# Second head's key tile in another PSUM bank, and GpSimd's products in the merge behind VectorE's low part

## The chip, the cores and the metric

The kernel runs on one core of a Trainium2 chip. The metric is the device time of one execution in microseconds. The kernel before was run three times: 4443.11, 4459.81 and 4470.95 us, median 4459.81 us.

## The reference, cut to what matters

One layer over 512 latent tokens and 256 context tokens, 2048 channels, all in fp32. A projection of the normalised and modulated input feeds multi-head latent attention (16 heads) and a Fourier branch; both are gated and merged; then comes a product-key retrieval over 16,384 experts. The part of the mixer that the change touches:

```python
k_c, v_c = _mla_kv(parts_c[0], parts_c[1], kv_norm_g[l], w_ukv[l], None)
k_x, v_x = _mla_kv(ckv_x, kr_x, kv_norm_g[l], w_ukv[l], rope)
q_x = _mla_q(cq_x, q_norm_g[l], w_uq[l], rope)

# _mixer_out
y_a = _attend_blocks(q, k, v).reshape(B, S, N_HEADS * V_DIM) @ w_o_mla
y_b = _fourier_mix(f) @ w_fourier
merged = jax.nn.sigmoid(ga) * y_a + jax.nn.sigmoid(gb) * y_b
return merged @ w_out
```

Beside it the modulation vectors `silu(c) @ w_mod` are computed. Those needed later are made in small portions beside other work, sixteen of them in the merge.

## The kernel before

**Products in three parts.** Each fp32 operand is split into a high part (ScalarE copies it to fp32r) and a low part (VectorE, or GpSimd, subtracts the high part from the original). `mm3` (L119) makes one product of three matmuls: high by high, high by low, low by high. A tile therefore passes from TensorE to ScalarE (high) to VectorE (low) before the next product can use it. The five engines each have their own program and meet at semaphores.

**PSUM.** Eight banks `pb[0]` to `pb[7]`, 512 columns each. `pp[k]` is the pair of banks 2k and 2k + 1. Scores are written to `pp[0]` and `pp[1]` in turn (768 columns), turned probabilities to `pp[3]`. In `attention_pair`, `B` is banks 4 and 5.

**The head pairs.** Sixteen heads are worked in eight pairs p, `attention_pair(p)` of TensorE at L2239. Ten projection tiles a pair are counted by `pj_done` (made), `pj_hi` and `pj_lo` (split): 0 the rotary query, 1 and 2 the queries, 3 the swapped rotary query, 4 and 5 the latent keys of the first and the second head (`key_part`, L2233), 6 the context keys of both, 7 to 9 the values (`value_rows`). Tiles 0 to 4 of pair p + 1 are made at the end of pair p, between its last turns, so that pair p ends with `key_part(p + 1, 0)` in bank 4 and `values(1)` in bank 5. ScalarE's `keep_out(h)` (L998) copies the output of head h from bank 4 + h and raises `o_set`. The next pair begins with a wait on `o_set`, then `key_part(p, 1)` in bank 5, the context keys in bank 4 (each tile n waits for `pj_lo` of tile n - 2), and `value_rows(0)` in bank 5, which waits for `pj_lo` of tile 5. After that come the scores, of which the first waits for `pj_lo` of tile 6 and each later one for the exponential two before it. The exponentials are ScalarE's (`weigh`, L1003).

**The merge.** Sixteen blocks m of 128 output channels, `merge(m, s, at)` of TensorE at L2360: 16 products of w_o with the attention output (48 matmuls into bank 1), a modulation sum `mod_sum` (L2157), 8 products of w_fourier with the Fourier output (24 matmuls into bank 0). Weights come by DMA into `wraw[1]` (w_o) and `wraw[0]` (w_fourier); ScalarE makes the high part (`w_split`, L876, L881), VectorE the low part (`w_split`, L1337, L1340), and `w_lo` counts the low parts: `w_lo` reaches 2m + NPX + 1 with the low part of w_o of block m (NPX is 49). VectorE's order in block m (`merge`, L1611) is: the reduction of the modulation product (`mod_reduce`, L1420), the first gated product from bank 1 (L1616), the low part of w_o of block m + 1, the second gated product from bank 0 (L1622), their sum (L1624), the low part of w_fourier of block m + 1.

**The modulation portions.** SyncE loads a [128, 16, 128] tile of `w_mod` into `mbuf` (`mod_unit`, L467) once the reduction before has been made; GpSimd multiplies it by `silu` in place (`unit`, L744, L746), VectorE reduces it (L1425), TensorE sums over the partitions (L2160). In the merge all sixteen use `mbuf[2]`, and GpSimd's loop at L767 waits for the load alone.

Of the kernel before, what the change touches and what calls it, by code (L numbers as in the profile page):

```python
# [29 lines left out]
D, T, TC = 2048, 512, 256  # L30
DC, TB, CB = D // P, T // P, TC // P
# [94 lines left out]
def layer_kernel(nc, a, out):  # L126
# [10 lines left out]
    with ctx:  # L137
# [250 lines left out]
        NPX = 49  # L388
# [334 lines left out]
        def _(pool):  # L723
# [33 lines left out]
            with pool.Fori(1, HEADS // 2) as p:  # L757
                pool.wait_ge(pw_hi, 2 * p + 1)
                for src, c0, c1 in q_parts:
# [4 lines left out]
                pool.wait_ge(pw_hi, 2 * p + 2)  # L764
                pool.tensor_tensor(pkl[:, :, :], praw_kv[:, :, :], pkh[:, :, :].bitcast(fp32),
                                   ALU.subtract).then_inc(pw_lo, 1)
            with pool.Fori(0, DC) as m:  # L767
                unit(2, 16 * m + 16)
            def inv_std(k, n):
                pool.wait_ge(var_set, n)  # L770
# [72 lines left out]
        def _(act):  # L843
# [106 lines left out]
            def tile_hi(p, n, dst, src):  # L950
                act.wait_ge(pj_done, 10 * p + n + 1)
                act.activation(dst, src, ACT.Copy).then_inc(pj_hi, 1)
# [32 lines left out]
            def attention_pair(p, last=False):  # L985
                B = (pb[4], pb[5])
                for h in range(2):
                    tile_hi(p, 4 + h, kTh[:, h, 0:T], B[h][:, :])
                tile_hi(p, 6, kTh[:, :, T:NKEY], B[0][:, :].rearrange("p (h t) -> p h t", h=2))

                def turned_hi(n):
                    act.wait_ge(p_turned, 8 * p + n + 1)
                    if n % 4 == 0 and (n > 0 or not isinstance(p, int) or p > 0):
                        act.wait_ge(pv_done, 2 * p + n // 4)
                    act.activation(pTh[:, :, P * (n % 4):P * (n % 4) + P],
                                   pp[3][:, 0:NKEY].rearrange("p (k t) -> p k t", k=KB), ACT.Copy).then_inc(pT_hi, 1)

                def keep_out(h):  # L998
                    act.wait_ge(pv_done, 2 * p + h + 1)
                    act.activation(oT[:, bass.ds(2 * p + h, 1), :].rearrange("p a t -> p (a t)"), pb[4 + h][:, :],  # L1000
                                   ACT.Copy).then_inc(o_set, 1)

                def weigh(n):  # L1003
                    act.wait_ge(nmx_set, 8 * p + n + 1)
                    if n >= 2 or not isinstance(p, int) or p > 0:
                        act.wait_ge(p_turned, 8 * p + n - 1)
                    act.activation(prob[n % 2][:, :], pp[n % 2][:, 0:NKEY], ACT.Exp, bias=nmx[:, n:n + 1], scale=SS,
                                   accum_out=rsum[:, n:n + 1]).then_inc(exp_done, 1)

                def turned_and_weigh(n):  # L1010
                    turned_hi(n)
                    weigh(n + 2)

                for n in range(6):
                    if n >= 2:
                        turned_hi(n - 2)
                    weigh(n)
                    if n in (1, 3, 5):
                        v = n // 2
                        tile_hi(p, 7 + v, vh[:, 2 * v:2 * v + 2, :, :],  # L1020
                                B[(7 + v) % 2][:, :].rearrange("p (b h d) -> p b h d", b=2, h=2))
                    if n == 2 and not last:
                        pair_split(p + 1, 0)
                act.wait_ge(pj_done, 10 * p + 10)
                if last:
                    act.wait_ge(dft_in, 32)
                    for w in range(2):
                        ins = act.activation(dth[:, w, :, :], dtraw[:, w, :, :], ACT.Copy)
                    ins.then_inc(dft_hi, 1)
                else:  # L1030
                    pair_split(p + 1, 1)
                turned_and_weigh(4)
                keep_out(0)
                if last:
                    turned_and_weigh(5)
                    f_high(0)
                    turned_hi(6)
                    g_high(0, 0)
                    turned_hi(7)
                    act.activation(dch[:, :, :, :], dcraw[:, :, :, :], ACT.Copy).then_inc(dft_hi, 1)  # L1040
                    g_high(0, 1)
                else:
                    queries(p + 1, lambda: turned_and_weigh(5), lambda: turned_hi(6), lambda: turned_hi(7))
                keep_out(1)
# [250 lines left out]
        def _(dve):  # L1295
# [180 lines left out]
            def tile_lo(p, n, dst, src, hi, more=None):  # L1476
                dve.wait_ge(pj_hi, 10 * p + n + 1)
                ins = dve.tensor_tensor(dst, src, hi.bitcast(fp32), ALU.subtract)
                if more is not None:
                    ins = more()  # L1480
                ins.then_inc(pj_lo, 1)
# [26 lines left out]
            def attention_pair(p, last=False):  # L1508
                B = (pb[4], pb[5])
                for h in range(2):  # L1510
                    tile_lo(p, 4 + h, kTl[:, h, 0:T], B[h][:, :], kTh[:, h, 0:T])
                tile_lo(p, 6, kTl[:, :, T:NKEY], B[0][:, :].rearrange("p (h t) -> p h t", h=2), kTh[:, :, T:NKEY])
                def row_max(n):
                    dve.wait_ge(s_done, 8 * p + n + 1)
                    dve.reduce_max(rmx[:, n:n + 1], pp[n % 2][:, 0:NKEY], AX.X).then_inc(mx_set, 1)
                    dve.wait_ge(mx_set, 8 * p + n + 1)
                    dve.tensor_scalar(nmx[:, n:n + 1], rmx[:, n:n + 1], -SS, None, ALU.mult).then_inc(nmx_set, 1)

                def normalise(n):
                    dve.wait_ge(exp_done, 8 * p + n + 1)  # L1520
                    dve.reciprocal(rinv[:, n:n + 1], rsum[:, n:n + 1]).then_inc(inv_set, 1)
                    dve.wait_ge(inv_set, 8 * p + n + 1)
                    dve.tensor_scalar(prob[n % 2][:, :], prob[n % 2][:, :], rinv[:, n:n + 1], None,
                                      ALU.mult).then_inc(prob_set, 1)

                def turned_lo(n):
                    dve.wait_ge(pT_hi, 8 * p + n + 1)
                    t = slice(P * (n % 4), P * (n % 4) + P)
                    dve.tensor_tensor(pTl[:, :, t], pp[3][:, 0:NKEY].rearrange("p (k t) -> p k t", k=KB),
                                      pTh[:, :, t].bitcast(fp32), ALU.subtract).then_inc(pT_lo, 1)  # L1530

                def lo_and_normalise(n):
                    turned_lo(n)
                    normalise(n + 2)

                for n in range(6):
                    row_max(n)
                    if n >= 1:
                        normalise(n - 1)
                    if n >= 2:  # L1540
                        turned_lo(n - 2)
                    if n in (1, 3, 5):
                        v = n // 2
                        tile_lo(p, 7 + v, vl[:, 2 * v:2 * v + 2, :, :],
                                B[(7 + v) % 2][:, :].rearrange("p (b h d) -> p b h d", b=2, h=2),
                                vh[:, 2 * v:2 * v + 2, :, :])
                row_max(6)
                normalise(5)
                row_max(7)
                lo_and_normalise(4)  # L1550
                if last:
                    dve.wait_ge(dft_hi, 1)
                    lo(dtl[:, 0, :, :], dtraw[:, 0, :, :], dth[:, 0, :, :]).then_inc(dft_split, 1)
                if last:
                    lo_and_normalise(5)
                    f_low(0)
                    turned_lo(6)
                    lo(dtl[:, 1, :, :], dtraw[:, 1, :, :], dth[:, 1, :, :]).then_inc(dft_split, 1)
                    g_low(0, 0)
                    turned_lo(7)  # L1560
                    g_low(0, 1)
                else:
                    queries(p + 1, lambda: lo_and_normalise(5), lambda: turned_lo(6), lambda: turned_lo(7))
# [465 lines left out]
            for n in range(2, NK):  # L2029
                run, half, pair, p = place(n)  # L2030
# [39 lines left out]
        def _(pe):  # L2070
# [162 lines left out]
            def key_part(p, h):  # L2233
                cols = slice(256 * h, 256 * h + NOPE)
                pe.wait_ge(pw_lo, 2 * p + 2)
                tile(p, 4 + h, T, lambda c: (pkh[:, c, cols], pkl[:, c, cols], ckvh[:, c, 0:T], ckvl[:, c, 0:T]),
                     pb[4 + h][:, :]).then_inc(pj_done, 1)

            def attention_pair(p, last=False):  # L2239
                B = (pb[4], pb[5])  # L2240
                if not isinstance(p, int) or p > 0:
                    pe.wait_ge(o_set, 2 * p)
                key_part(p, 1)
                for h in range(2):
                    cols = slice(256 * h, 256 * h + NOPE)
# [40 lines left out]
                def values(h):  # L2286
# [4 lines left out]
                                 k == 0, k == KB - 1)  # L2291
                    mm.then_inc(pv_done, 1)

                value_rows(0)
                pe.wait_ge(pj_lo, 10 * p + 7)
                scores(0)
# [319 lines left out]
```

## Time and profile before

| | us |
|---|---|
| three runs | 4443.11, 4459.81, 4470.95 |
| median | 4459.81 |
| profiled execution | 4460.83 |
| its span, first to last instruction | 4459.2 |
| TensorE busy in it | 4164.6 (93%) |
| VectorE busy | 2912.6 (65%) |
| ScalarE busy | 1387.9 (31%) |
| GpSimd busy | 1297.7 (29%) |

The profile is of one execution. Times in a timeline count from the span's first instruction. Durations of matmuls that follow each other overlap, so the time of a row of matmuls is read from their starts. An idle time stands with the instruction that ended it and the instruction that released it.

### The profile page before, as it was taken

The page shows a single profiled execution, that of the slowest core. Times are in us where ns is not written, and L with a number is a line of the kernel's source. Part 1 is how long each engine was busy: PE and PEld are TensorE (multiplying, and loading weights), DVE is VectorE, ACT ScalarE, POOL GpSimd, SP SyncE. Part 2 cuts the span into 40 slices and gives each one's busy share as a digit, 9 for nine tenths or more (in the row PEclk, how much of TensorE's full clock was granted, in tenths as well). Part 3 has the DMA queues.
Part 4 walks back from the last instruction along what each step waited for, and adds up shares of the span by engine and source line. Part 5 has one row for each costly group of instructions (what it writes and reads, how often), then busy time and mean ns, then how long its engine had stood idle before and what let it go on. Part 6 is the DMA issues. An engine that isn't in the chain of part 4 may idle for free.

```text
span 4459.2 us, 55963 instructions
## 1 busy us (share of the span) xinstructions
PE 4164.6 (93%) x20971; PEld 3597.0 (81%) x20971; DVE 2912.6 (65%) x3257; ACT 1387.9 (31%) x1600; POOL 1297.7 (29%) x667
## 2 busy tenths in 40 slices
PE   7799999999999999898989998899997999999996
PEld 2488888888877778688988998799986888888885
DVE  0423776666646655656999875577774777777776
ACT  0322333444431121322323774222222222222221
POOL 0001333111101100223655444577760121212110
PEclk9899999999999999898999999999998999999998
DMA  8324776100125552664555679999995988888883
GB/s 290 114 64 143 212 212 200 36 33 33 45 81 170 180 187 85 169 161 108 174 169 161 167 187 254 323 359 350 351 353 194 338 313 327 332 316 310 306 300 132
DMA packets 667498, 918.64 MB, mean 206 GB/s; under 512 B 129195, under 2 KB 494819, under 8 KB 631139
## 3 DMA queue, kind: packets, MB, share of 16 engines
q1 hardware_dynamic: 589427, 563.97, 40.7%
q0 software_dynamic: 40928, 285.23, 17.5%
q10 hardware_dynamic: 37008, 67.65, 5.2%
q8 instruction: 83, 1.36, 0.1%
q14 instruction: 52, 0.43, 0.0%
HBM read 847.54 MB, written 69.21 MB: 206 GB/s over the span
## 4 chain that ended last, share of the span: by engine, by line
PE 59%; issue 15%; DVE 11%; DMA 10%; ACT 2%; POOL 1%; SPq 1%; ACTq 0%; POOLq 0%; DVEq 0%
PE ps L121 19%; PE ps L122 18%; PE ps L123 18%; DMA pu<-in_peer_u_dram 8%; DVE ring L1923 2%; PE ps L2528 2%; DVE pT L1795 2%; DMA wm<-in_w_mod_dram 2%; PE ps L2081 2%; DVE wl L1340 1%; POOL pql L760 1%; ACT wh L881 1%; DVE ring_e L1807 1%; SPq L615 0%; DVE tk_best L1773 0%
## 5 line engine op out<-in xcount | busy, mean ns | idle before, releaser
L121 PE MATMUL ps<-h2h,pTuh 128*128 128x384 f32 x2048 | 706.8, 345 | 78.1 <-POOL pTul L785 77.2
L785 POOL TENSOR_TENSOR pTul<-pT,pTuh 128x1024 fp32r<-128x1024 f32 x256 | 647.3, 2529 | 412.5 <-ACT pTuh L1175 410.9
L122 PE MATMUL ps<-h2l,pTuh 128*128 128x384 f32 x2048 | 693.3, 339 | 0.0
L123 PE MATMUL ps<-h2h,pTul 128*128 128x384 f32 x2048 | 693.0, 338 | 0.0
L121 PE MATMUL ps<-vDh,coh 128*128 128x512 f32 x1536 | 601.9, 392 | 28.8 <-DVE col L1448 28.8
L122 PE MATMUL ps<-vDl,coh 128*128 128x512 f32 x1536 | 601.4, 392 | 0.0
L123 PE MATMUL ps<-vDh,col 128*128 128x512 f32 x1536 | 600.9, 391 | 0.0
L1175 ACT ACTIVATE pTuh<-pT 128x1024 fp32r<-128x1024 f32 x256 | 271.4, 1060 | 763.6 <-DVE pT L1795 759.7
L1795 DVE STREAM_TRANSPOSE pT<-pu 128x1024 f32<-128x1024 f32 x256 | 316.6, 1240 | 252.8 <-DMA pu<-in_peer_u_dram 201.6
L1263 ACT ACTIVATE vDh<-vraw 128x2048 fp32r<-128x2048 f32 x128 | 245.4, 1918 | 711.7 <-PE ps L123 621.8
L121 PEld LDWEIGHTS ps<-h2h,pTuh 128*128 128x128 f32 x2048 | 392.1, 191 | 89.5 <-POOL pTul L785 73.3
L1448 DVE TENSOR_TENSOR vDl<-vraw,vDh 128x2048 fp32r<-128x2048 f32 x128 | 293.4, 2292 | 257.4 <-ACT vDh L1263 256.6
L807 POOL DMA_INDIRECT ring<-in_peer_v_dram,sidx x128 | 183.4, 1433 | 819.2 <-DVE acc L1943 766.4
L122 PEld LDWEIGHTS ps<-h2l,pTuh 128*128 128x128 f32 x2048 | 391.9, 191 | 0.0
L123 PEld LDWEIGHTS ps<-h2h,pTul 128*128 128x128 f32 x2048 | 390.9, 191 | 0.0
L746 POOL TENSOR_TENSOR mbuf<-mbuf,silu 128x2048 f32<-128x2048 f32 x64 | 233.6, 3650 | 504.4 <-DMA mbuf<-in_w_mod_dram 503.7
L1340 DVE TENSOR_TENSOR wl<-wraw,wh 128x2048 fp32r<-128x2048 f32 (+1 forms) x81 | 260.0, 3210 | 175.7 <-ACT wh L881 175.6
L121 PEld LDWEIGHTS ps<-vDh,coh 128*128 128x128 f32 x1536 | 290.8, 189 | 93.0 <-issue 25.7
L123 PEld LDWEIGHTS ps<-vDh,col 128*128 128x128 f32 x1536 | 290.6, 189 | 60.9
L122 PEld LDWEIGHTS ps<-vDl,coh 128*128 128x128 f32 x1536 | 290.5, 189 | 60.5
L121 PE MATMUL ps<-hxh,wh 128*128 128x512 f32 x784 | 310.1, 396 | 10.6 <-DVE wl L1340 10.0
L122 PE MATMUL ps<-hxl,wh 128*128 128x512 f32 x784 | 306.4, 391 | 0.0
(347 smaller groups left out, 7854.0 us busy)
## 6 DMA issues: line engine op xcount, KB each, us to landing
vraw<-in_peer_v_dram SPq DMA_DIRECT2D x128, 1024.0 KB, 7.0
mbuf<-in_w_mod_dram SPq DMA_DIRECT2D x64, 1024.0 KB, 6.0
pu<-in_peer_u_dram ACTq DMA_DIRECT2D x256, 256.0 KB, 6.6
pu<-in_peer_u_dram SPq DMA_DIRECT2D x256, 256.0 KB, 6.1
wraw<-in_w_in_dram SPq DMA_DIRECT2D x48, 1024.0 KB, 8.3
wm<-in_w_mod_dram SPq DMA_DIRECT2D x16, 2048.0 KB, 8.6
gelu_scratch<-act_g SPq DMA_DIRECT2D x128, 192.0 KB, 3.8
route_scratch<-route SPq DMA_DIRECT2D x24, 1024.0 KB, 6.0
```

Source lines behind the costliest of these rows:

```text
L121: pe.matmul(out, lh, rh, start=first, stop=False)
L122: pe.matmul(out, lh, rl, start=False, stop=False)
L123: return pe.matmul(out, ll, rh, start=False, stop=last)
L746: pool.tensor_tensor(mbuf[s][:, :, :], mbuf[s][:, :, :], silu[:, :, 0:1].to_broadcast([P, DC, P]), ALU.mult).then_inc(mu_prod, 1)
L785: pool.tensor_tensor(pTul[s][:, c, :], pT[s][:, c, :], pTuh[s][:, c, :].bitcast(fp32), ALU.subtract).then_inc(u_lo, 1)
L807: pool.indirect_dma_start(ring[n % 4][:, :], None, v_rows, bass.IndirectOffsetOnAxis(ap=sidx[:, k:k + 1], axis=0)).then_inc(ring_in[n % 4] ...
L1175: act.activation(pTuh[s][:, 8 * h:8 * h + 8, :], pT[s][:, 8 * h:8 * h + 8, :], ACT.Copy).then_inc(u_hi, 1)
L1263: act.activation(vDh[s][:, :, :], vraw[s][:, :, :], ACT.Copy).then_inc(w_hi, 1)
L1340: dve.tensor_tensor(wl[s][:, 0:n, :], wraw[s][:, 0:n, :], wh[s][:, 0:n, :].bitcast(fp32), ALU.subtract).then_inc(w_lo, 1)
L1448: return dve.tensor_tensor(dst, src, hi.bitcast(fp32), ALU.subtract)
L1795: dve.transpose(pT[s][:, c, :].rearrange("p c (b j) -> p b c j", b=4), pu[s][:, :, 256 * h:256 * h + 256].rearrange("p b (c j) -> p b c j" ...
L1923: dve.scalar_tensor_tensor(out=ring[n % 4][:, :], in0=ring[n % 4][:, :], scalar=1.0, in1=h2tok, op0=ALU.mult, op1=ALU.mult, accum_out=dots ...
```

## The change

Three edits in the head pairs, one in GpSimd's loop.

- The latent key tile of the second head (tile 5) is written to bank 2, the first half of `pp[1]`, instead of bank 5. ScalarE's and VectorE's splits of the tile read it there.
- TensorE's wait on `o_set` moves from the start of `attention_pair` to the point ahead of `value_rows(0)`, the next to write bank 5. `key_part(p, 1)` and the context keys are issued ahead of it.
- GpSimd's loop over the sixteen products of the merge has its first one taken out. In the others the product waits, before it waits for its load, until `w_lo` has reached 2m + NPX + 1, the low part of w_o of block m.

```diff
--- before.py
+++ after.py
@@ -764,7 +764,9 @@
                 pool.wait_ge(pw_hi, 2 * p + 2)
                 pool.tensor_tensor(pkl[:, :, :], praw_kv[:, :, :], pkh[:, :, :].bitcast(fp32),
                                    ALU.subtract).then_inc(pw_lo, 1)
-            with pool.Fori(0, DC) as m:
+            unit(2, 16)
+            with pool.Fori(1, DC) as m:
+                pool.wait_ge(w_lo, 2 * m + NPX + 1)
                 unit(2, 16 * m + 16)
             def inv_std(k, n):
                 pool.wait_ge(var_set, n)
@@ -985,7 +987,7 @@
             def attention_pair(p, last=False):
                 B = (pb[4], pb[5])
                 for h in range(2):
-                    tile_hi(p, 4 + h, kTh[:, h, 0:T], B[h][:, :])
+                    tile_hi(p, 4 + h, kTh[:, h, 0:T], (pb[4], pb[2])[h][:, :])
                 tile_hi(p, 6, kTh[:, :, T:NKEY], B[0][:, :].rearrange("p (h t) -> p h t", h=2))
 
                 def turned_hi(n):
@@ -1508,7 +1510,7 @@
             def attention_pair(p, last=False):
                 B = (pb[4], pb[5])
                 for h in range(2):
-                    tile_lo(p, 4 + h, kTl[:, h, 0:T], B[h][:, :], kTh[:, h, 0:T])
+                    tile_lo(p, 4 + h, kTl[:, h, 0:T], (pb[4], pb[2])[h][:, :], kTh[:, h, 0:T])
                 tile_lo(p, 6, kTl[:, :, T:NKEY], B[0][:, :].rearrange("p (h t) -> p h t", h=2), kTh[:, :, T:NKEY])
                 def row_max(n):
                     dve.wait_ge(s_done, 8 * p + n + 1)
@@ -2234,12 +2236,10 @@
                 cols = slice(256 * h, 256 * h + NOPE)
                 pe.wait_ge(pw_lo, 2 * p + 2)
                 tile(p, 4 + h, T, lambda c: (pkh[:, c, cols], pkl[:, c, cols], ckvh[:, c, 0:T], ckvl[:, c, 0:T]),
-                     pb[4 + h][:, :]).then_inc(pj_done, 1)
+                     (pb[4], pb[2])[h][:, :]).then_inc(pj_done, 1)
 
             def attention_pair(p, last=False):
                 B = (pb[4], pb[5])
-                if not isinstance(p, int) or p > 0:
-                    pe.wait_ge(o_set, 2 * p)
                 key_part(p, 1)
                 for h in range(2):
                     cols = slice(256 * h, 256 * h + NOPE)
@@ -2291,6 +2291,8 @@
                                  k == 0, k == KB - 1)
                     mm.then_inc(pv_done, 1)
 
+                if not isinstance(p, int) or p > 0:
+                    pe.wait_ge(o_set, 2 * p)
                 value_rows(0)
                 pe.wait_ge(pj_lo, 10 * p + 7)
                 scores(0)
```

## Rows read from the trace of the kernel before

**Rows 1.** the page: busy time of the engines, and clock by slice

```profile
PE 4164.6 (93%) x20971; PEld 3597.0 (81%) x20971; DVE 2912.6 (65%) x3257; ACT 1387.9 (31%) x1600; POOL 1297.7 (29%) x667
...
PEclk9899999999999999898999999999998999999998
```

**Rows 2.** groups of instructions, 820 to 1260 us

```profile
L121 PE MATMUL ps<-ckvh,pkh 128*128 128x512 f32 (+1 forms) x112 | 39.2, 350 | 8.6 <-ACT oT L1000 6.4 <-DVE ql L1478 2.2
```

**Rows 3.** timelines of TensorE, ScalarE and VectorE, one boundary between pairs; start, duration

```profile
967.36 0.39 PE L123 MATMUL ps<-pTh,vl 128*128 128x512 f32 x1
968.70 0.49 PE L121 MATMUL ps<-ckvh,pkh 128*128 128x512 f32 x1 [0.95 <-ACT oT L1000]
...
967.87 0.60 ACT L1000 ACTIVATE oT<-ps 128x512 f32 x1 [3.47 <-PE ps L123]
968.37 0.59 ACT L952 ACTIVATE kTh<-ps 128x512 fp32r<-128x512 f32 x1
...
965.13 0.69 DVE L1505 TENSOR_TENSOR qrl<-rt,qrl 64x512 fp32r<-64x512 f32 x1
968.99 0.69 DVE L1478 TENSOR_TENSOR kTl<-ps,kTh 128x512 fp32r<-128x512 f32 x1 [3.17 <-ACT kTh L952]
```

**Rows 4.** list of waits, 1300 to 1605 us: total, times, longest

```profile
PE ps L121 <- DVE wl L1340: 15.7, 13, 1.8
```

**Rows 5.** timeline of VectorE in the merge; start, duration, engine, line

```profile
1327.90 2.28 DVE L1340 TENSOR_TENSOR wl<-wraw,wh 128x2048 fp32r<-128x2048 f32 x1
1335.18 0.69 DVE L1622 TENSOR_TENSOR mt<-ps,gate 128x512 f32<-128x512 f32 x1 [5.01 <-PE ps L123]
1336.02 1.18 DVE L1624 TENSOR_TENSOR merged<-mt,mt 128x512 f32 x1
1337.12 1.21 DVE L1340 TENSOR_TENSOR wl<-wraw,wh 128x1024 fp32r<-128x1024 f32 x1
1338.26 3.81 DVE L1425 TENSOR_REDUCE mred<-mbuf 128x128 f32<-128x2048 f32 x1
...
1348.01 5.41 DVE L1340 TENSOR_TENSOR wl<-wraw,wh 128x2048 fp32r<-128x2048 f32 x1 [1.26 <-ACT wh L881]
```

**Rows 6.** timelines of GpSimd, ScalarE and SyncE's queue in the merge

```profile
1333.03 3.63 POOL L746 TENSOR_TENSOR mbuf<-mbuf,silu 128x2048 f32<-128x2048 f32 x1 [9.37 <-DMA mbuf<-in_w_mod_dram]
1347.65 3.63 POOL L746 TENSOR_TENSOR mbuf<-mbuf,silu 128x2048 f32<-128x2048 f32 x1 [11.00 <-DMA mbuf<-in_w_mod_dram]
1366.10 3.63 POOL L746 TENSOR_TENSOR mbuf<-mbuf,silu 128x2048 f32<-128x2048 f32 x1 [14.82 <-DMA mbuf<-in_w_mod_dram]
...
1346.06 1.92 ACT L881 ACTIVATE wh<-wraw 128x2048 fp32r<-128x2048 f32 x1 [9.82 <-PE ps L123]
...
1359.82 0.38 SPq L470 DMA_DIRECT2D mbuf<-in_w_mod_dram  x1
```

**Rows 7.** timeline of TensorE in the merge

```profile
1334.98 0.39 PE L121 MATMUL ps<-oh,wh 128*128 128x512 f32 x1
...
1345.86 0.28 PE L2160 MATMUL ps<-ones,mred 128*128 128x2 f32 x2
1346.00 0.48 PE L121 MATMUL ps<-yh,wh 128*128 128x512 f32 x1
...
1351.32 0.39 PE L123 MATMUL ps<-yh,wl 128*128 128x512 f32 x1
1353.56 0.49 PE L121 MATMUL ps<-oh,wh 128*128 128x512 f32 x1 [1.85 <-DVE wl L1340]
...
1355.09 0.63 PE L121 MATMUL ps<-oh,wh 128*128 128x512 f32 x1
```

**Rows 8.** merge blocks as windows: length, busy by engine (count), clock, DMA, GB/s

```profile
1346.06:1366.43 20.37, 18.52 (x76) 14.81 (x75) 12.19 (x6) 2.98 (x3) 3.96 (x2) 0.92 0.56 170
1366.43:1383.21 16.78, 16.78 (x76) 13.66 (x75) 10.43 (x6) 2.98 (x3) 3.29 (x1) 1.00 0.60 185
...
1581.56:1599.41 17.85, 16.87 (x75) 13.66 (x76) 11.40 (x6) 4.80 (x3) 3.63 (x1) 1.00 0.18 61
```

## The prediction

> **What bounds the kernel now.** I read the page's busy table and its slices first. TensorE is busy for 93% of the span, no other engine for more than 65%, and the granted clock is at or near full in nearly every slice [rows 1]. So the span is TensorE's queue, and an edit can only be worth the pauses it takes out of that queue, or the matmuls that ran at the lower clock behind a pause. The diff touches two stages: the eight head pairs (about 820 to 1260 us) and the sixteen merge blocks (about 1311 to 1605 us). I asked the list of groups for the first and the list of waits for the second, what ends TensorE's pauses there: ScalarE's copy of the head output, 6.4 us [rows 2], and VectorE's low part of the weights, 15.7 us in 13 pauses [rows 4]. Then I read one boundary between pairs and one merge block instruction by instruction, since an idle time in a group is less than the pause costs.
>
> How fast matmuls follow each other has to be read from start times, because the durations overlap: the 48 matmuls of L2367 start at 1334.98 and the next product at 1345.86, so one takes (1345.86 - 1334.98) / 48 = 0.227 us [rows 7].
>
> **Part one, the head pairs.** Before, `values(1)` of a pair writes bank 5, ScalarE copies that bank out (L1000), and only then may TensorE start `key_part(p, 1)` of the next pair, because it writes bank 5 too. In the trace the last matmul of `values(1)` starts at 967.36 and the first of `key_part` at 968.70 [rows 3]. Without a pause it would start 0.227 us later, so the pause costs 1.34 - 0.23 = 1.11 us; the first matmul behind it takes 0.33 us to the next (start to start) instead of 0.23, 0.10 more. That is 1.21 us, at seven boundaries: 8.5 us. The lower price is the idle time alone, 6.4 us in the group [rows 2].
>
> What is late next? With bank 2, `key_part(p, 1)` follows at once, from 967.59 to 12 x 0.227 = 2.7 us later, 970.3. Bank 2 is the first half of the score bank `pp[1]`; its last user, the exponential of score 7, lies ahead of turn 7, which TensorE has already passed. Its other condition, the rotary query part (L1505), ended at 965.82 [rows 3]. Behind it comes the context key tile, which needs VectorE's low part of the first head's keys. ScalarE's order does not change: head copy at 967.87, key copy at 968.37, and VectorE ends at 968.99 + 0.69 = 969.68 [rows 3], 0.6 us before 970.3. The moved wait on `o_set` stands ahead of `value_rows(0)`, two products later (24 matmuls of 256 columns more), and its copy has ended at 968.47. `value_rows(0)` also waits for the second head's low part, now about 1.2 us earlier like the matmuls that feed it. I see nothing that takes the place of the wait: I take 8.4 us, with 0 and 8.5 as bounds. No DMA and no queue other than TensorE's is moved.
>
> **Part two, the merge.** Block m on TensorE: 48 matmuls of w_o (10.88 us), the small modulation sum, 24 matmuls of w_fourier, then w_o of block m + 1. From the end of w_o, ScalarE makes the high part (1346.06, 1.92 us [rows 6]) and VectorE the low part, while w_fourier runs from 1346.00 to 1351.32 + 0.23 = 1351.55 [rows 7]. The low part of 2048 elements takes 2.28 us alone, but 5.41 us at 1348.01 [rows 5]. GpSimd's product ran from 1347.65 to 1351.28 [rows 6]: VectorE ends at 1353.42, that is 2.14 us after GpSimd ended, so it stood still while GpSimd worked. TensorE paused 1.85 us and went on at 1353.56 [rows 7]. Behind this pause some matmuls last 0.63 us instead of 0.39 (1355.09), and the window has a granted clock of 0.92, so for a while the lower of the two clock levels was granted, 1.2 instead of 2.4 GHz. The block took 20.37 us against 16.78 for the next: less the pause that leaves 1.74, of which I put 1.5 to the clock and the rest to the restart [rows 7, 8].
>
> The Trainium skill (SBUF — State Buffer, "Who interferes with whom") says that a VectorE instruction with two SBUF inputs and a GpSimd instruction that reads SBUF take turns as wholes, the one that starts second waiting. The 5.41 us row agrees. By it the new order moves the block onto whatever VectorE does next with two SBUF inputs, which is priced below from rows.
>
> After the change the product of block m starts when the low part of w_o of m has ended. Take the end of w_o as t = 0, as in [rows 5, 6, 7]. High part to 2.0, low part 1348.01 - 1346.06 = 1.95 to 4.25, product 4.3 to 7.9; w_fourier ends at 5.5. The low part is ready 1.2 us early and the pause goes. VectorE goes on with the first product from PSUM (0.69 us, not slowed at 1335.18 though GpSimd worked until 1336.66), then the sum of the two, which has two SBUF inputs. At 1336.02 that sum ended at 1337.20, 0.54 us after GpSimd [rows 5, 6]: here it would end at 8.4. Then w_fourier's low part, 1.21, to 9.6, and the reduction, 3.81, to 13.4 [rows 5]. TensorE wants the low part at 16.5 and the reduction at 16.4 (5.5 + 10.9). So VectorE is about 0.5 us later than before at these steps and TensorE has 3 us in hand.
>
> The next load: the reduction ends at 13.4 and the load of `mbuf` is issued behind it. In the trace it was issued at 1359.82 and the product it feeds began 6.3 us later [rows 6]; that gives 19.7, or 3.2 in the next block, 1.1 us before the low part ends at 4.3. So neither the load nor anything behind it on SyncE's queue (the next w_o load, wanted a block later) is on TensorE's path. On GpSimd only the next products queue behind the new wait. At the end, `out_low(0)` stands in VectorE's order ahead of the second gated product of block 15. Its load (1 MB, like `mbuf`'s) is issued behind w_fourier's low part, at 9.6 in block 14's count; with 6.3 to land, 1.92 for the high part and 2.28 for the low part that is 20.1, against 16.6 + 5.5 = 22.1 when the product is due. No cost.
>
> The sum: a block without pause is 10.88 (w_o) + 0.14 + 5.55 (w_fourier) = 16.57 us. The block 1366.43 to 1383.21, where the product hardly mattered, took 16.78 [rows 8]. The fourteen blocks from 1346.06 to 1599.41 took 253.35 us. At 16.57 they would take 232.0, which saves 21.4; at 16.78 they save 18.4. I take 21, since the low part is no longer even close to deciding; the 1.5 us of the low clock behind the first pause is in it. The low part before them, at 1327.90, was unblocked with 2.28 us [rows 5] and gives nothing. Sum: 8.4 + 21.0 = 29.4 us. The profiled execution took 4460.83 us (span 4459.2), which is 1 us over the median of 4459.81, so this gives 4431.4 there and 4430.4 against the median: I say 4431, -0.65%.
>
> **Later stages.** All begin when TensorE reaches them and keep their distances, so they should move by 29 us and not change. What can change is the clock. The drop at 1355.09 followed a pause of 1.85 us; the twelve later ones are (15.7 - 1.8) / 12 = 1.2 us on average, and the last window, like the second, is at 1.00 [rows 4, 7, 8]. Such drops stand in other slices as well [rows 1], and a shift of the work may add or take away a few; each like this one is worth 1.5 us. I allow 10 us either way. The three runs of before, 4443.11 to 4470.95, say that a median can be 10 us off by itself. About 1% is what a measurement of this kernel can tell from no change: 44.6 us.
>
> **Rivals.**
> - *Both parts as told:* -29 us, 4431. Speaks for it: both pauses end on the very instruction that the edit frees. Chance 0.72.
> - *Only the merge pays:* the first low part of the keys becomes the next wait in the pairs. This needs ScalarE's copy and the key copy to end 0.6 us later than in [rows 3] before it shows at all, and it gives the 8.4 us back only at 1.8 us. -21 us, 4439. Chance 0.07.
> - *Only the pairs pay:* the product is then in the way of another step. The reduction of block m must end by 16.4 and I have it at 13.4; or the load lands so late that the product runs over VectorE's low part of the next block. The wait forbids the second by itself, since the product of m + 1 can't be ahead of that low part. So -8 us, 4451. Chance 0.07. The same time comes if fourteen more drops of the clock eat the merge's 21 us.
> - *It gains more:* shorter pauses also take away low-clock stretches downstream and the median falls by over 44.6 us. That needs ten more drops gone: 4414 and less. Chance 0.08.
> - *It is slower:* load, product (3.63) and reduction (3.81) form a ring, each waiting for the one before, and the new wait hangs it behind the low part of w_o in each block. VectorE comes to the reduction at 9.6 and the product ends at 7.9, so it may be 1.7 us late; with the 1.1 us of the load that bears loads of up to 6.3 + 1.1 + 1.7 = 9.1 us. Beyond, VectorE stands before the reduction, and its queue holds the next low part of w_o: each further us costs 15 us in all. The gain of 29.4 is gone at 9.1 + 2.0 = 11.1 us, and 1% slower needs 9.1 + (29.4 + 44.6) / 15 = 14.0 us. The trace has 6.3 us [rows 6]. 4475 to 4510. Chance 0.02.
> - *It does not do what it says:* `w_lo` may already stand at the count when the load lands. In the trace the product started at 1347.65, before the low part had begun [rows 5, 6], so the wait does bind, unless loads come 2.7 us later; in that case there was no clash to remove either. Chance 0.04, 4451.
>
> **How the numbers follow.** Faster by over 1% is the fourth case with a share of the first's spread: 0.10. Slower by over 1%: 0.02. The rest, 0.88, lies within 1%. The range takes the first three cases with 10 us for clock and scatter: 4413 to 4452.
>
> **What would show it.** Right: the PE pauses ended by L1000 and by L1340 in the merge are gone or near zero; the L1340 rows of 2048 elements take 2.3 us; merge blocks are 16.6 to 16.8 us apart; L1624 takes about 2 us; the products start right behind L1340's end. Wrong: pauses of TensorE ahead of the context key tile ended by L1478, or ahead of L2160 ended by L1425; or merge blocks still near 18 us.

## The result, and the profile after

| | before | after |
|---|---|---|
| runs | 13 | 13 |
| median, us | 4456.23 | 4437.26 |
| lowest to highest | 4439.87 to 4470.95 | 4427.46 to 4444.07 |
| profiled execution | 4460.83 | 4434.09 |
| its span | 4459.2 | 4432.4 |
| head pairs, first to last head copy (L1000, now L1002) | 408.6 | 398.9 |
| merge, first to last gated product (L1616, now L1618) | 272.1 | 250.7 |

The ratio is 0.9957 with an interval of 0.9941 to 0.9973: 19 us faster in the timed runs (12 to 26), 26.7 us between the two profiled executions. Forecast was 29.4. Lines behind L767 have moved by two in the profile after.

The head of the page after, for [rows 1]:

```profile
span 4432.4 us, 55970 instructions
...
PE 4157.4 (94%) x20971; PEld 3599.0 (81%) x20971; DVE 2896.7 (65%) x3257; ACT 1386.9 (31%) x1600; POOL 1299.0 (29%) x667
```

TensorE is busy for 4157.4 us instead of 4164.6 and the span is 26.8 us shorter: 19.6 us of what went was pauses, the other 7.2 us busy time.

In the pairs, the list of waits from 800 to 1250 us (us in total, times, longest):

```profile
PE ps L121 <- DVE ql L1480: 2.2, 7, 0.4
...
PE ps L121 <- DVE qrl L1507: 1.0, 1, 1.0
PE ps L121 <- ACT oT L1002: 0.7, 1, 0.7
```

The wait for the head copy stood in [rows 2] with 6.4 us of the seven boundaries; what is left of it, 0.7 us once, lies behind the last pair, where the Fourier stage waits for it. No matmul waits for a low part of the keys in its place. The 2.2 us on L1480 are waits for the low part of the queries (`ql`), which stand in [rows 2] too.

In the merge, the same list from 1290 to 1590 us has no TensorE wait on the low part at all (15.7 us in [rows 4]). What GpSimd waits for shows the edit:

```profile
POOL mbuf L746 <- DVE wl L1342: 182.1, 14, 13.9
POOL mbuf L746 <- DMA mbuf<-in_w_mod_dram: 152.7, 2, 143.5
```

Fourteen of the products now wait for VectorE, and none of these for its load. The other two are the one that was taken out of the loop and the first one left in it. One merge block on VectorE, against [rows 5] (start, duration):

```profile
1336.46 0.69 DVE L1618 TENSOR_TENSOR mt<-ps,gate 128x512 f32<-128x512 f32 x1 [4.10 <-PE ps L123]
1338.41 2.29 DVE L1342 TENSOR_TENSOR wl<-wraw,wh 128x2048 fp32r<-128x2048 f32 x1 [1.26 <-ACT wh L883]
1342.15 0.69 DVE L1624 TENSOR_TENSOR mt<-ps,gate 128x512 f32<-128x512 f32 x1 [1.44 <-PE ps L123]
1342.98 2.07 DVE L1626 TENSOR_TENSOR merged<-mt,mt 128x512 f32 x1
1344.97 1.21 DVE L1342 TENSOR_TENSOR wl<-wraw,wh 128x1024 fp32r<-128x1024 f32 x1
1346.11 3.80 DVE L1427 TENSOR_REDUCE mred<-mbuf 128x128 f32<-128x2048 f32 x1
1353.03 0.69 DVE L1618 TENSOR_TENSOR mt<-ps,gate 128x512 f32<-128x512 f32 x1 [3.12 <-PE ps L123]
```

On GpSimd, against [rows 6]:

```profile
1340.88 3.63 POOL L746 TENSOR_TENSOR mbuf<-mbuf,silu 128x2048 f32<-128x2048 f32 x1 [13.94 <-DVE wl L1342]
1357.44 3.63 POOL L746 TENSOR_TENSOR mbuf<-mbuf,silu 128x2048 f32<-128x2048 f32 x1 [12.94 <-DVE wl L1342]
```

And TensorE at the end of w_fourier and the start of w_o, against [rows 7]:

```profile
1341.72 0.39 PE L123 MATMUL ps<-yh,wl 128*128 128x512 f32 x1
1341.95 0.39 PE L121 MATMUL ps<-oh,wh 128*128 128x512 f32 x1
```

The low part is back at 2.29 us (5.41 before), the sum L1626 has taken the block on (2.07 instead of 0.69), and TensorE goes on 0.23 us after the start of its last matmul, its usual step. The block as a window, and the whole merge, against [rows 8] (length, busy by engine with counts, clock, DMA share, GB/s):

```profile
1336.46:1353.03 16.57, 16.57 (x76) 13.75 (x75) 10.61 (x6) 2.98 (x2) 3.63 (x1) 1.00 0.58 171
...
1317.80:1568.50 250.70, 250.50 (x1113) 207.78 (x1114) 158.05 (x92) 44.55 (x30) 54.42 (x15) 0.99 0.61 184
```

16.57 us a block, as computed from [rows 7].

### The profile page after: what moved, and what is told of

It reads as the page before. It is cut to its first block, busy times and chain, and to the rows that moved or that the text cites. A ratio compares the mean times of both kernels' runs of the same rounds, so it can differ in the third digit from the quotient of the medians.

```text
span 4432.4 us, 55970 instructions
## 1 busy us (share of the span) xinstructions
PE 4157.4 (94%) x20971; PEld 3599.0 (81%) x20971; DVE 2896.7 (65%) x3257; ACT 1386.9 (31%) x1600; POOL 1299.0 (29%) x667
## 4 chain that ended last, share of the span: by engine, by line
PE 62%; issue 15%; DVE 9%; DMA 9%; POOL 2%; ACT 1%; SPq 1%; ACTq 0%; POOLq 0%; DVEq 0%
PE ps L121 19%; PE ps L122 19%; PE ps L123 19%; DMA pu<-in_peer_u_dram 7%; DVE ring L1925 2%; PE ps L2530 2%; DMA wm<-in_w_mod_dram 2%; DVE pT L1797 2%; PE ps L2083 2%; POOL pql L760 1%; DVE ring_e L1809 1%; SPq L615 0%; DVE tk_best L1775 0%; ACTq L1170 0%; POOL pTul L787 0%
## 5 line engine op out<-in xcount | busy, mean ns | idle before, releaser
L1342 DVE TENSOR_TENSOR wl<-wraw,wh 128x2048 fp32r<-128x2048 f32 (+1 forms) x81 | 226.5, 2796 | 175.7 <-ACT wh L883 175.6
```

Source lines behind the costliest of these rows:

```text
L1342: dve.tensor_tensor(wl[s][:, 0:n, :], wraw[s][:, 0:n, :], wh[s][:, 0:n, :].bitcast(fp32), ALU.subtract).then_inc(w_lo, 1)
```

## The experiments

Twelve runs: eight kernels that differ from both, and four repeats. The question had two parts: is each half worth what it was said to be worth, and why did the timed runs gain 19 us where the two stages alone lost 9.7 + 21.4 = 31.1 us in the profiles?

**The halves.** `pairs_only` is the change without its edit of GpSimd's loop; `merge_only` is the kernel before with that edit alone:

```diff
-            with pool.Fori(0, DC) as m:
+            unit(2, 16)
+            with pool.Fori(1, DC) as m:
+                pool.wait_ge(w_lo, 2 * m + NPX + 1)
                 unit(2, 16 * m + 16)
```

> Only the head pairs are changed (bank 2, wait on o_set moved); GpSimd's products in the merge run as before. Theory (both parts pay by themselves): the last head copy minus the first falls from 408.6 to about 400 us, the merge keeps blocks of about 18 us, and the kernel is 8 to 10 us faster than before, ratio about 0.998. Rival (the pairs' gain is eaten by a later wait, and the whole gain is the merge's): ratio 1.000.

> Only GpSimd's loop is changed (the product of block m waits for the low part of w_o). Theory: the merge blocks are 16.57 us apart, 21 us less from first to last than in the first profile, and the pairs keep 408.6 us. In total 21 us faster, ratio 0.9953, if the kernel before always loses what its first profile shows; 8 to 12 us, ratio 0.9975, if the clash in the kernel before differs from run to run with the time a load takes.

> The changed kernel, unchanged, beside its two halves on one chip. Theory: merge 250.7 us from the first to the last gated product within 0.5 us, and the gain is the sum of the gains of the two halves within 3 us.

All three ran on one chip with 29 runs of the kernel before, median 4462.16 us:

| | median, us | ratio, interval | pairs | merge |
|---|---|---|---|---|
| `pairs_only` | 4457.27 | 0.9979 (0.9954 to 1.0004) | 400.0 | 273.0 |
| `merge_only` | 4444.93 | 0.9969 (0.9948 to 0.9990) | 408.6 | 251.0 |
| `after_again` | 4438.69 | 0.9950 (0.9931 to 0.9969) | 398.9 | 250.8 |

By the medians the pairs give 4.9, the merge 17.2, both 23.5 us, the sum within 2 us. The intervals are wide: the merge's reaches from 4.5 to 23 us, so it holds the 21 us as well as the 8 to 12 us that were expected under the two theories, and the pairs' reaches 1.0004. What shows the pairs' gain is the stage length of the profile, 8.6 us shorter; in the nine profiles with the moved wait it is 398.9 to 400.1 us. Here is the group of the key products in `pairs_only` (busy, mean ns, idle before and its releasers), where the 6.4 us of [rows 2] are gone:

```profile
L121 PE MATMUL ps<-ckvh,pkh 128*128 128x512 f32 (+1 forms) x112 | 38.4, 343 | 2.1 <-DVE ql L1478 2.1
```

**The bank without the wait.** `bank_only` is the change with one line put back:

```diff
                 B = (pb[4], pb[5])
+                if not isinstance(p, int) or p > 0:
+                    pe.wait_ge(o_set, 2 * p)
                 key_part(p, 1)
```

(and taken out ahead of `value_rows(0)`).

> The changed kernel with the wait on o_set back at the start of attention_pair: the other bank alone. Theory (the wait, not the bank, was the cost, and the bank only permits the move): the pause of 0.95 us ahead of key_part ended by L1002 is back at all seven boundaries, the last head copy minus the first is 408 us, the merge keeps its 250.7 us. Rival (writing bank 5 itself was slow): 399 us.

One run of 4447.51 us, pairs 408.6 us, merge 251.6 us, and the idle time is back:

```profile
L121 PE MATMUL ps<-ckvh,pkh 128*128 128x512 f32 (+1 forms) x112 | 39.1, 349 | 8.6 <-ACT oT L1002 6.5 <-DVE ql L1480 2.1
```

So the other bank by itself does nothing, and the rival that writing bank 5 is slow falls. That it is needed for the move is read from the program: `key_part(p, 1)` would otherwise write the bank that ScalarE still copies.

**The kernel before, again.** Two more profiles of it, without any edit.

> The kernel before, unchanged, for a second profile. Theory A (the clash in the merge depends on the time the load takes, so it differs from run to run): the first to the last gated product are clearly less than 272.1 us apart, by 5 us or more. Theory B (the clash is fixed and a later stage gives the rest back): 272 us again within 1 us, and the retrieval's first to last GELU differs from 1282.7 us instead.

> The kernel before, unchanged, for a third profile. Theory (the clash needs the load to land within 2 us behind the end of w_o; in some executions it doesn't): merge shorter than 268 us in this profile, or 272 to 273 us a fourth time, in which case profiled executions hold the clash steady and what varies in the timed ones is not seen by a profile.

`before_again` took 4480.61 us, with a merge of 272.9 us, and from its first to its last GELU it took 1297.0 us instead of 1282.7: by itself this is theory B. `before_third` took 4442.38 us, with a merge of 253.5 us and 1282.3 us between the GELUs: theory A. So both vary, the merge by 19 us and the retrieval by 15 us. The forecast had the merge as fixed, so it is the merge that is followed here. Waits of TensorE on the low part, first in `before_again`, from 1300 to 1605 us:

```profile
PE ps L121 <- DVE wl L1340: 17.0, 14, 1.7
```

and in `before_third`:

```profile
PE ps L121 <- DVE wl L1340: 1.5, 1, 1.5
```

It is the same program. GpSimd's products in `before_third`:

```profile
1348.38 3.63 POOL L746 TENSOR_TENSOR mbuf<-mbuf,silu 128x2048 f32<-128x2048 f32 x1 [11.76 <-DMA mbuf<-in_w_mod_dram]
1368.20 5.01 POOL L746 TENSOR_TENSOR mbuf<-mbuf,silu 128x2048 f32<-128x2048 f32 x1 [16.19 <-DMA mbuf<-in_w_mod_dram]
1384.86 4.92 POOL L746 TENSOR_TENSOR mbuf<-mbuf,silu 128x2048 f32<-128x2048 f32 x1 [11.64 <-DMA mbuf<-in_w_mod_dram]
1400.97 5.38 POOL L746 TENSOR_TENSOR mbuf<-mbuf,silu 128x2048 f32<-128x2048 f32 x1 [11.19 <-DMA mbuf<-in_w_mod_dram]
...
1566.66 5.36 POOL L746 TENSOR_TENSOR mbuf<-mbuf,silu 128x2048 f32<-128x2048 f32 x1 [11.21 <-DMA mbuf<-in_w_mod_dram]
```

and VectorE (low part; then the first gated product, which marks the end of w_o, the low part, the sum and the reduction; then the next low part):

```profile
1349.10 5.06 DVE L1340 TENSOR_TENSOR wl<-wraw,wh 128x2048 fp32r<-128x2048 f32 x1 [1.26 <-ACT wh L881]
...
1365.48 0.69 DVE L1616 TENSOR_TENSOR mt<-ps,gate 128x512 f32<-128x512 f32 x1 [5.01 <-PE ps L123]
1367.43 2.29 DVE L1340 TENSOR_TENSOR wl<-wraw,wh 128x2048 fp32r<-128x2048 f32 x1 [1.25 <-ACT wh L881]
...
1372.01 1.75 DVE L1624 TENSOR_TENSOR merged<-mt,mt 128x512 f32 x1
...
1374.82 3.82 DVE L1425 TENSOR_REDUCE mred<-mbuf 128x128 f32<-128x2048 f32 x1
...
1384.00 2.29 DVE L1340 TENSOR_TENSOR wl<-wraw,wh 128x2048 fp32r<-128x2048 f32 x1 [1.26 <-ACT wh L881]
```

In block 2 the product began at 1348.38, ahead of the low part at 1349.10, as in [rows 5, 6], and the low part took 5.06 us. In block 3 it began at 1368.20, 0.77 us behind the low part at 1367.43. Now VectorE was first: 2.29 us, and GpSimd stood still, 5.01 us instead of 3.63. From there on it was so in each block, to the last. SyncE's queue shows when the loads were issued:

```profile
1360.64 0.38 SPq L470 DMA_DIRECT2D mbuf<-in_w_mod_dram  x1
...
1378.81 0.38 SPq L470 DMA_DIRECT2D mbuf<-in_w_mod_dram  x1
```

The load issued at 1360.64 fed the product at 1368.20, 7.6 us later, where [rows 6] have 6.3. Why this load took longer isn't shown. And why does the order stay? With VectorE first the load was issued 13.3 us behind the end of w_o (1378.81 - 1365.48). With GpSimd first it is hardly different, in the kernel before 13.1 us for the block from 1383.21:

```profile
1396.32 0.38 SPq L470 DMA_DIRECT2D mbuf<-in_w_mod_dram  x1
...
1401.18 0.69 DVE L1616 TENSOR_TENSOR mt<-ps,gate 128x512 f32<-128x512 f32 x1 [5.03 <-PE ps L123]
1402.41 3.63 POOL L746 TENSOR_TENSOR mbuf<-mbuf,silu 128x2048 f32<-128x2048 f32 x1 [14.71 <-DMA mbuf<-in_w_mod_dram]
```

What differs is the length of the block, 16.57 us with VectorE first and 18.0 with GpSimd first, which gives the load 1.4 us more. The low part starts 1.95 us into the next block in both. So by these numbers (an estimate) VectorE stays first unless a load takes less than 16.57 + 1.95 - 13.3 = 5.2 us, and GpSimd stays first unless one takes more than 18.0 + 1.95 - 13.1 = 6.8 us. In the four profiles without the new wait (`before`, `before_again`, `before_third`, `pairs_only`) the times from issue to product, from the second load of the merge on, are 5.4 to 6.3 us but for two. One is the 7.6 us above. The other, 7.7 us in `pairs_only`, came in a block of 20.6 us and turned nothing. Either order repeats itself.

**A product released with the high part.** `with_high`:

```diff
-                pool.wait_ge(w_lo, 2 * m + NPX + 1)
+                pool.wait_ge(w_hi, 2 * m + NPX + 1)
```

> The changed kernel, but the product of block m waits for the high part of w_o (w_hi at 2m + NPX + 1) instead of the low part, so that GpSimd's product and VectorE's low part start on the same signal in every block: the clash at its largest and at a fixed place. If GpSimd gets ahead: low part 1.95 to about 5.6 + 2.1 = 7.8 us behind the end of w_o, w_fourier ends at 5.5, a pause of 2.2 to 2.4 us and blocks of about 18.9 us, the merge 285 us from first to last gated product, 34 to 38 us slower than the changed kernel. If VectorE gets ahead: low parts of 2.3 us, GpSimd blocked instead, blocks of 16.57 us, same time as the changed kernel. Theory A (the runs of the kernel before scatter because the clash depends on when the load lands): with the clash pinned to a signal the timed runs scatter as little as the changed kernel's, some 20 us from lowest to highest. Theory B (scatter comes from elsewhere): they scatter like before, 35 us or more.

Median 4435.88 us, ratio 0.9944 (0.9923 to 0.9965), merge 251.7 us, 13 us from lowest to highest. My first reading of this kernel, the clash at its largest, fell; the second came true, VectorE gets ahead. GpSimd's products 2 to 4:

```profile
1342.41 5.64 POOL L746 TENSOR_TENSOR mbuf<-mbuf,silu 128x2048 f32<-128x2048 f32 x1 [12.43 <-ACT wh L883]
1359.19 5.43 POOL L746 TENSOR_TENSOR mbuf<-mbuf,silu 128x2048 f32<-128x2048 f32 x1 [11.13 <-DMA mbuf<-in_w_mod_dram]
1376.89 4.30 POOL L746 TENSOR_TENSOR mbuf<-mbuf,silu 128x2048 f32<-128x2048 f32 x1 [12.27 <-DMA mbuf<-in_w_mod_dram]
```

and VectorE beside the second of them:

```profile
1358.84 2.29 DVE L1342 TENSOR_TENSOR wl<-wraw,wh 128x2048 fp32r<-128x2048 f32 x1 [1.26 <-ACT wh L883]
...
1363.42 1.75 DVE L1626 TENSOR_TENSOR merged<-mt,mt 128x512 f32 x1
```

Only one product was held by the new wait, at 1342.41. The two shown behind it, and the eleven after those, were released by their loads and still came behind the low part: one late product turns the order round and it stays so. That is the short order of `before_third`, brought about on purpose.

**A later product, and none on GpSimd.** `late_product` waits for one low part more; `dve_product` takes GpSimd's loop out and has VectorE make the sixteen products. First `late_product`, then what `dve_product` adds:

```diff
-                pool.wait_ge(w_lo, 2 * m + NPX + 1)
+                pool.wait_ge(w_lo, 2 * m + NPX + 2)
```

```diff
             def merge(m, s, last=False):
+                dve.wait_ge(mu_in[2], 16 * m + 16)
+                dve.tensor_tensor(mbuf[2][:, :, :], mbuf[2][:, :, :], silu[:, :, 0:1].to_broadcast([P, DC, P]),
+                                  ALU.mult).then_inc(mu_prod, 1)
                 mod_reduce(m + 32, 2, s)
```

> The changed kernel, but the product of block m waits for the low part of w_fourier as well (w_lo at 2m + NPX + 2), some 4 us later. Theory: the sum L1626 is no longer blocked (0.69 us), w_fourier's low part ends at 8.1 after the end of w_o, product 8.2 to 11.8, reduction 11.8 to 15.6, 0.8 us ahead of TensorE's modulation sum at 16.4; the load issued at 15.6 lands at 21.5 to 22, well ahead of the next product at 24.7. Blocks stay at 16.57 us: same time as the changed kernel, ratio to before about 0.995. Rival (load, product and reduction in series behind the low part are the bound): blocks over 17 us, ratio 0.998 or more.

> The changed kernel, but the sixteen products of the merge are made by VectorE itself ahead of its reduction, so GpSimd does nothing in the merge. Theory (the cost was only the mutual blocking of VectorE and GpSimd): low parts of 2.28 us, sums of 0.69, products of 2.3 us on VectorE, reduction ending about 14.2 us behind the end of w_o, blocks of 16.57 us, same time as the changed kernel within 3 us. Rival (VectorE becomes the bound or the load behind the later reduction does): blocks over 17 us.

`late_product`: 4436.95 us, ratio 0.9943 (0.9921 to 0.9966), merge 251.6 us. The sum is free and the reduction now waits for GpSimd. TensorE waits for the reduction only in the first block, as it does in the changed kernel:

```profile
1364.28 0.69 DVE L1626 TENSOR_TENSOR merged<-mt,mt 128x512 f32 x1
...
1370.03 3.82 DVE L1427 TENSOR_REDUCE mred<-mbuf 128x128 f32<-128x2048 f32 x1 [3.92 <-POOL mbuf L746]
```

`dve_product`: 4432.42 us, ratio 0.9940 (0.9915 to 0.9965), merge 251.1 us. All of VectorE's work runs at its own length:

```profile
1356.32 2.29 DVE L1338 TENSOR_TENSOR wl<-wraw,wh 128x2048 fp32r<-128x2048 f32 x1 [1.26 <-ACT wh L879]
...
1360.89 0.69 DVE L1625 TENSOR_TENSOR merged<-mt,mt 128x512 f32 x1
...
1362.64 2.28 DVE L1611 TENSOR_TENSOR mbuf<-mbuf,silu 128x2048 f32<-128x2048 f32 x1
1365.04 3.83 DVE L1423 TENSOR_REDUCE mred<-mbuf 128x128 f32<-128x2048 f32 x1
```

Both have blocks of 16.57 us. But `late_product` is at the edge: its reduction ends at 1370.03 + 3.82 = 1373.85 and TensorE's modulation sum starts at 1374.12, 0.3 us later. In `dve_product` the same distance is 1.9 us (1368.87 to 1370.74). `dve_product` has the lowest median of all, but not by more than the intervals allow; repeated as `dve_again` it took 4437.54 us.

**A clash that depends on no load.** On top of `dve_product`, GpSimd makes products in blocks 1 to 15 whose results nothing uses, SBUF to SBUF, started by a signal. The diff is cut to its core; SyncE and ScalarE also wait for the last of them at the end of the merge:

```diff
+            def idle_products(m, first=False):
+                if not first:
+                    pool.wait_ge(idle_set, 2 * m - 2)
+                pool.wait_ge(w_out_, 2 * m + NPX - 1)
+                for k, to in enumerate((wh[0], wl[0])):
+                    pool.tensor_tensor(to[:, 8:DC, :], yh[:, 2 * k:2 * k + 2, :].bitcast(fp32)
+                                       .rearrange("p a (b c) -> p (a b) c", c=P),
+                                       silu[:, 8:DC, 0:1].to_broadcast([P, 8, P]), ALU.mult).then_inc(idle_set, 1)
```

`clash_at_start` has `w_used` in place of `w_out_`, which is the end of w_o itself.

> The kernel with the real products of the merge on VectorE (run dve_product), and in addition GpSimd makes idle products in blocks 1 to 15: two of 1024 elements, SBUF to SBUF, started by VectorE's first gated product (w_out_ at 2m + NPX - 1), 0.8 us behind the end of w_o, which is where the kernel before has its product in the profile, but with no load ahead of it. Their results are used by nothing. Theory: VectorE's low part begins at 1.95, waits until about 4.5 and ends at 6.4 to 6.7; TensorE pauses about 1.1 us a block, the merge goes from 251 to 267 to 269 us, and since nothing in it depends on a load, the timed runs show the same 16 to 18 us over dve_product as the profile and scatter by no more than 20 us. Rival (timed executions lose less than profiled ones also with a pinned clash): 10 us or less over dve_product.

> As clash_at_gate, but the idle products start with the end of w_o itself (w_used at 2m + NPX - 1), 0.8 us earlier. Theory (VectorE waits for the end of GpSimd's instruction): low part ends at about 3.8 + 2.1 = 5.9, pause 0.4 us a block, the merge 256 to 258 us, 5 to 8 us over dve_product. So the cost follows the time at which GpSimd ends, one for one. Rival (any overlap costs the same): the same time as clash_at_gate.

> dve_product unchanged, as the base of the two kernels with idle products on the same chip: merge 251 us, the timed median within 5 us of that of the changed kernel (ratio to before 0.994 to 0.996).

With 29 runs of the kernel before on this chip, median 4460.11 us:

| | median, us | ratio, interval | merge |
|---|---|---|---|
| `dve_again` | 4437.54 | 0.9951 (0.9932 to 0.9969) | 251.0 |
| `clash_at_gate` | 4438.20 | 0.9952 (0.9935 to 0.9969) | 252.5 |
| `clash_at_start` | 4445.50 | 0.9964 (0.9947 to 0.9981) | 261.9 |

`clash_at_gate` did not do what it was built for: its merge was expected at 267 to 269 us. VectorE in it, and GpSimd:

```profile
1353.45 2.87 DVE L1355 TENSOR_TENSOR wl<-wraw,wh 128x2048 fp32r<-128x2048 f32 x1 [1.26 <-ACT wh L895]
```

```profile
1352.28 1.90 POOL L776 TENSOR_TENSOR wh<-yh,silu 128x1024 fp32r<-128x1024 f32 x1 [10.75 <-DVE mt L1634]
1354.14 3.95 POOL L776 TENSOR_TENSOR wl<-yh,silu 128x1024 fp32r<-128x1024 f32 x1
```

I had made one product of 2048 elements into two of 1024. VectorE's low part, ready at 1353.45, waited only for the first (to 1352.28 + 1.90 = 1354.18) and then got ahead of the second, which took 3.95 us instead of 1.9. `clash_at_start` begins 0.8 us earlier, so the low part comes while the second runs:

```profile
1356.84 4.01 DVE L1355 TENSOR_TENSOR wl<-wraw,wh 128x2048 fp32r<-128x2048 f32 x1 [1.26 <-ACT wh L895]
```

```profile
1354.93 1.91 POOL L776 TENSOR_TENSOR wh<-yh,silu 128x1024 fp32r<-128x1024 f32 x1 [13.53 <-PE ps L123]
1356.80 1.91 POOL L776 TENSOR_TENSOR wl<-yh,silu 128x1024 fp32r<-128x1024 f32 x1
```

The second ends at 1358.71 and the low part at 1360.85, 2.14 us later, exactly as far behind GpSimd's end as in [rows 5, 6]. TensorE's pauses, from 1290 to 1600 us:

```profile
PE ps L121 <- DVE wl L1355: 6.3, 14, 0.4
```

The low part ends 6.0 us behind the end of w_o (5.9 expected) and the pause is the 0.4 that was expected, but not the merge of 256 to 258 us: 0.45 us of idle time a block make (261.9 - 251.0) / 14 = 0.78 us a block. An idle time in a row leaves out the overlap of the durations (0.39 - 0.23) and the slower restart. The rival that any overlap costs the same falls: 252.5 against 261.9 us. Timed, the pinned clash costs 4445.50 - 4437.54 = 8.0 us where the profile has 10.9; with deviations of 9 and 7 us over twelve runs each, that is 8 us with some 7 us either way (an estimate), which fits the profile but is too wide to say that timed runs lose as much.

## Why the prediction was right, and where a size was off

- **What bounds the kernel** held. TensorE's pauses at both places went, and both stages became shorter by about what was forecast, as far as one profile tells.
- **The pairs, 8.4 us.** 408.6 to 398.9 us in the profiles, 8.6 us in `pairs_only`. `bank_only` shows that the bank gives nothing without the move, and no low part of the keys became the next wait.
- **One merge block.** From the end of w_o (1336.46): the product at 4.4 us (4.3 forecast), the sum ends at 8.6 (8.4), w_fourier's low part at 9.7 (9.6), the reduction at 13.5 (13.4), the block 16.57 (16.57). GpSimd now holds up the sum instead of the low part, and this cost nothing, since the reduction still ends 3 us before TensorE wants it.
- **The load's 1.1 us in hand** held: no product behind the first two waited for its load. The rival that the load makes it slower needed 11 us a load. Even `late_product`, about 4 us later, lost nothing, though with only 0.3 us in hand at the modulation sum.
- **The merge term, 21 us, was mis-sized.** As a difference of profiles it is 21.4. But I took the loss of one execution for that of every one. The kernel before has two ways to run its merge, 272 to 273 us and 253.5 us, and the edit gives 21 to 22 us on the first and under 3 on the second. The hint stood in the rows I quoted: at 1347.65 GpSimd was only 0.36 us ahead of VectorE's low part at 1348.01 [rows 5, 6], and in the next block the product came 1.9 us earlier in the block than in this one. So the clash hung on when a load lands, and I gave that no price. The last rival spoke of it, but asked for loads 2.7 us later in each block; one load 1.3 us later, once, was enough.
- **How much of the shortfall this is** stays open. Span less pairs and merge leaves 3778.5, 3797.3 and 3778.5 us in the three profiles of the kernel before, 3782.8 and 3797.2 in the two of the changed one. This rest varies as much as the merge does, and nothing says that it was the same in both sets of timed runs. If it was (an estimate), the medians of 4456.23 and 4462.16 us, beside those of the changed kernel from the same sets of runs, leave the kernel before a merge of 260 and 264.5 us: between its two orders.
- **Later stages.** I said that they keep their length, with 10 us for the clock. The output product did (both 180 us from the last second gated product of the merge to the last L1646). The retrieval's stage from the last routing copy to the last GELU took 608.2 us before and 611.4 after. The kernel before alone had 608.2, 620.6 and 607.7 there, the changed one 611.4 and 626.5; over all profiles it took from 606.2 (`dve_product`) to 626.5 (`after_again`), with no relation to the edits that I can see. So -9.7 - 21.4 and 4.3 us back in the rest make the 26.8 us between the two spans. What sets that stage's length was not tried.
- **The scatter.** Before, four sets of runs spread over 31 to 50 us; the changed kernel spread over 17 and 18, `merge_only` over 17, `with_high` over 13, `pairs_only`, which keeps the clash, over 32. A range grows with the number of runs (10 to 29 here), but the standard deviations say the same: 10 to 14 us before and 10 in `pairs_only`, 5 to 6 in the other four. That fits two orders in the merge; `dve_again` with 28 us and `clash_at_start` with 25 (9 and 7 us of deviation) show that it isn't the only source. How often the kernel before falls into which order was not counted: three profiles with that merge have 272 to 273 us (the one of [rows 8], `before_again`, `pairs_only`), one has 253.5.

The forecast of 4431 us is 6 us under the median of 4437.26, inside its range, and the change lies within 1% as forecast. The gain itself was over-stated by half, 29.4 against 19 us (12 to 26); beside its halves on the other chip it was 23.5 (14 to 31).

## What to carry to other kernels

When VectorE and GpSimd both work from SBUF, put the GpSimd instruction behind the VectorE instruction that TensorE waits for, not merely somewhere else: here it cost nothing, because the steps that it then held up had 3 us in hand. Where the order of two engines hangs on when a load lands, one profile shows one order; take a second profile of the same kernel before putting a price on the pause. And look whether a wait at the head of a stage can be moved down by giving one tile another bank; it could here, since the other bank's last reader was already behind a wait that the engine had passed.

## What the runs showed of the hardware

- An instruction of VectorE with two SBUF inputs and a product of GpSimd run one after the other, in either direction: 2.28 us become 5.41 with GpSimd first, or 3.63 become 4.92 to 5.64 with VectorE first (less where they meet only at the end). The Trainium skill (SBUF — State Buffer, "Who interferes with whom") says that whichever starts first gets the shared ports for its whole instruction; the rows of `before_third` agree in both directions, 5.06 us for VectorE in block 2 and 5.01 for GpSimd in block 3. What I had not expected is what follows from it in a loop: each order makes itself come true in the next block, and in `before_third` one load of 7.6 us instead of 6.3 turned it, in a stage where the two orders are 19 us apart.
- Between two GpSimd instructions in a row VectorE gets in: the low part waited 0.7 us for the first of two idle products, and the second then took 3.95 instead of 1.9 us. Whether cutting the real product in two would have helped the kernel before wasn't tried.
